# Encoder trunk on 8 cores: the front end rebuilt around one ordered pass over x

**Profiler page.** How to read it: one execution, slowest core, us unless ns; L and a number is a source line. 1 busy time by engine, 2 the same in 40 slices (tenths; PEclk the granted TensorE clock), 3 DMA queues, 4 the chain that set the end, 5 groups by cost and what they waited for, 6 DMA issues and landing times.

```text
span 2745.9 us, 46818 instructions; the slowest of 8 cores (2741.9 to 2745.9 us)
## 1 busy us (share of the span) xinstructions
PE 2500.4 (91%) x18780; PEld 1658.4 (60%) x18780; DVE 1199.9 (44%) x2042; ACT 922.3 (34%) x1379; POOL 135.8 (5%) x225
## 2 busy tenths in 40 slices
PE   4779894389999999999999999999999999999996
PEld 1248542155767777666666666666666666666664
DVE  2362355372433333432322123556446536635644
ACT  3221211315777767772111123642112202201233
POOL 0000000020000000000000000000000000000002
PEclk8789997699999999999999999999999999999998
DMA  7131213220000010012745474234534434445445
GB/s 218 62 64 30 37 31 79 82 47 15 8 8 5 8 31 8 5 21 43 139 85 116 100 154 77 47 61 74 89 63 78 84 66 76 82 78 92 77 72 123
DMA packets 37793, 180.93 MB, mean 66 GB/s; under 512 B 3664, under 2 KB 11216, under 8 KB 29904
## 3 DMA queue, kind: packets, MB, share of 16 engines
q0 software_dynamic: 28944, 131.94, 28.3%
q1 hardware_dynamic: 8640, 46.01, 5.3%
HBM read 301.46 MB, written 8.40 MB: 113 GB/s over the span
## 4 chain that ended last, share of the span: by engine, by line
PE 86%; DVE 6%; ACT 3%; DMA 2%; issue 1%; DVEq 0%; ACTq 0%; SPq 0%
PE ps L757 22%; PE ps L769 11%; PE ps L635 8%; PE ps L577 7%; PE ps L552 4%; PE ps L642 4%; PE ps L654 4%; PE ps L435 4%; PE ps L413 4%; PE ps L399 3%; PE ps L558 2%; PE ps L560 2%; PE ps L451 2%; ACT n_sq L799 1%; DVE n_rstd L1067 1%
## 5 line engine op out<-in xcount | busy, mean ns | idle before, releaser
L757 PE MATMUL ps<-h,wslg 128*128 128x342 bf16 (+1 forms) x4224 | 615.8, 308 | 0.0
L757 PEld LDWEIGHTS ps<-h,wslg 128*128 128x128 bf16 x4224 | 409.4, 97 | 205.4
L899 ACT ACTIVATE pT<-ps 128x768 bf16<-128x768 f32 (+1 forms) x576 | 414.4, 740 | 154.0 <-PE ps L552 80.8
L1024 ACT ACTIVATE cbuf<-ubuf,cst 128x1025 f32<-128x1025 f32 x88 | 109.3, 1242 | 550.9 <-DVE ubuf L1063 550.9
L769 PE MATMUL ps<-aT,wslg 128*128 128x342 bf16 (+3 forms) x1848 | 270.0, 308 | 0.0
L769 PEld LDWEIGHTS ps<-aT,wslg 128*128 128x128 bf16 x1848 | 179.1, 97 | 89.8
L635 PE MATMUL ps<-hq,wslg 128*128 128x342 bf16 (+1 forms) x1440 | 224.2, 308 | 0.0
L577 PE MATMUL ps<-dv,pT 128*128 128x129 bf16 (+1 forms) x2304 | 193.8, 220 | 17.2 <-DVE dd L1213 17.2
L577 PEld LDWEIGHTS ps<-dv,pT 128*128 128x128 bf16 (+1 forms) x2304 | 160.6, 105 | 57.0 <-issue 26.3
L552 PE MATMUL ps<-dqm,dk 128*128 128x384 bf16 (+1 forms) x768 | 175.1, 310 | 11.3 <-ACT pT L899 6.2
L635 PEld LDWEIGHTS ps<-hq,wslg 128*128 128x128 bf16 x1440 | 139.5, 97 | 69.4
(11 more groups left out here) (222 smaller groups left out, 2903.8 us busy)
## 6 DMA issues: line engine op xcount, KB each, us to landing
wslg<-wflat POOLq DMA_DIRECT2D x103, 512.0 KB, 5.2
wslg<-wflat POOLq DMA_DIRECT2D x23, 1024.0 KB, 12.8
wslg<-wflat POOLq DMA_DIRECT2D x28, 704.0 KB, 6.3
wsl<-wflat POOLq DMA_DIRECT2D x17, 1024.0 KB, 10.1
xblk<-xkv SPq DMA_DIRECT2D x4, 4096.0 KB, 15.6
xqb<-xqn SPq DMA_DIRECT2D x3, 2736.0 KB, 10.4
...
```

What stands on the lines that cost most here:

```text
L757: m = pe.matmul(ps[:, b, 0:n], lhsT=wv[:, kc, :], rhs=h3[:, kc, c0:c0 + n], start=kc == 0, stop=kc == KC - 1)
L899: act.activation(out=pT[:, u % 4, :, 0:n], in_=ps[:, u % 2 * 2:u % 2 * 2 + 2, 0:n], func=AF.Exp, scale=float(64.0 ** -0.5 if kind == "d" e ...
```

**Timings so far.**

- time, median of 3 runs: 2749.45 us (2748.27 to 2955.4)
- profiled execution, its own time: 2747.45 us
- span of its slowest core: 2745.9 us (all cores 2741.9 to 2745.9)
- mean granted TensorE clock: 0.958 on that core, 0.958 to 0.959 on all
- busy: TensorE, VectorE, ScalarE: 2500.4 us (91%), 1199.9 us (44%), 922.3 us (34%)
- chain that ended last, by engine: PE 86%, DVE 6%, ACT 3%, DMA 2%, issue 1%

**Reference program.**

```python
def rms_norm(x, g):
    y = x * lax.rsqrt(jnp.mean(x * x, axis=-1, keepdims=True) + EPS)
    return y * g

def hybrid_mixer(h, ...):
    z = h @ w_in
    c_q, c_kv, k_pe, dq, dk, dv, gate_logits = jnp.split(z, _in_split_points(), axis=-1)
    q = rms_norm(c_q, g_q_norm) @ w_uq          # 8 heads of 128 + 64 (rope)
    kv = rms_norm(c_kv, g_kv_norm) @ w_ukv      # 8 heads of 128 + 128
    k_pe = apply_rope(k_pe, cos_m, sin_m)
    y_a = mla_attention(...) @ w_o_mla
    dq = apply_rope(dq, cos_d, sin_d)           # 8 heads x 2 x 64
    dk = apply_rope(dk, cos_d, sin_d)
    o = rms_norm(diff_attention(dq, dk, dv, lam), g_diff_sub) * (1.0 - lam_init)
    y_b = o @ w_o_diff
    g_a, g_b = jnp.split(jax.nn.sigmoid(gate_logits), 2, axis=-1)
    return (g_a * y_a + g_b * y_b) @ w_out

x = x + hybrid_mixer(rms_norm(x, g_mix_norm), ...)   # D = 2048, SEQ = 2048, BATCH = 4
x = x + memory_cross_attention(rms_norm(x, g_cross_norm), rms_norm(mem, g_mem_norm), ...)
x = x + conv_ffn(rms_norm(x, g_ffn_norm), w_up, conv_w, conv_b, w_down)   # FFN 5632
return rms_norm(x, g_final)
```

**Modification.** The tokens of a core are reordered on the host: its 1025 queries come first, then the other keys, so one `h` serves keys and queries. `h` is now x times the gain only, without the root mean square; it is kept in two tiles, `hA` (queries, with a copy of one column) and `hB`. The squares are summed over the 16 chunks on VectorE, one matmul with ones finishes the sum, and the root (logarithm and exponential) is multiplied in afterwards: into the cosine and sine tables, per token into `dv` as ScalarE copies it out, into `ckv` together with its own root, and into `cq`'s norm, `qn` and the gates. x comes in 16 pieces of 1 MB through five slots. The order on TensorE becomes `ckv` and half of `dv` by block, the other half of `dv`, `kpe`, `dk`, `dq`; the second reading of the queries, its norm and its tables are gone. `dv` has tiles of 512 columns instead of two of 256, its weights two loads of 2 MB (in SBUF), and `dq`'s PSUM banks go from two to six. Later tiles move by a few bytes to KB.

```diff
...
 def weight_blocks():
 
     blocks = [(("ckv", b), "w_in", 0, KC, C_CKV + b * 256, 256) for b in range(2)]
-    blocks += [(("dv", b), "w_in", 0, KC, C_DV + b * 256, 256) for b in range(4)]
+    blocks += [(("dva",), "w_in", 0, KC, C_DV, 512), (("dvb",), "w_in", 0, KC, C_DV + 512, 512)]
     blocks += [(("kpe",), "w_in", 0, KC, C_KPE, 64)]
     blocks += [(("dk", b), "w_in", 0, KC, C_DK + b * 256, 256) for b in range(4)]
     blocks += [(("dq", b), "w_in", 0, KC, C_DQ + b * 256, 256) for b in range(4)]
...
+    hA = at(B, "hA", [128, KC, Q], BF16)
+    hB = at(B + 32832, "hB", [128, KC, 1024], BF16)
+    hq = hA
+
+    ckvn = at(B + 65600, "ckvn", [128, 4, T], BF16)
+    kpe = at(B + 81984, "kpe", [128, T], BF16)
...
+    xst = [at(B + p, "xst%d" % i, [128, 4, 512], F32) for i, p in enumerate((86080, 94400, 102720, 111040, 195200))]
...
+    wckv = at(B + 146048, "wckv", [128, 2, 4096], BF16)
+    wdva = at(B + 162432, "wdva", [128, 1, 8192], BF16)
+    wdvb = at(B + 178816, "wdvb", [128, 1, 8192], BF16)
...
 
+    def x_slot(blk, i):
+
+        return ((0, 1, 2, 3), (4, 1, 2, 3), (4, 2, 3, 4), (3, 4, 3, 4))[blk][i]
+
...
                 emptied[bank2] = (DVE, ("rope_sin", r))
 
             pw.wait_ge(DVE.sem, DVE.at("ones"))
-            for blk in range(4):
-                norm("n1", blk, KC, 512, n1_sq, blk % 2)
+
+            def h_at(kc, t0, n):
+
+                return hA[:, kc, t0:t0 + n] if t0 < 1024 else hB[:, kc, t0 - 1024:t0 - 1024 + n]
+
+            tiles = list(range(6))
+
+            def ckv_tiles(blk, ccs, chunk_first=False):
+
+                t0 = blk * 512
+                for cc in ccs:
+                    bank_of["ckv", blk, cc] = turn_of(tiles)
+                    loaded(("ckv", cc // 2))
+                order = [(kc, cc) for kc in range(KC) for cc in ccs] if chunk_first else [(kc, cc) for cc in ccs for kc in range(KC)]
+                for kc, cc in order:
+                    wv = weights(("ckv", cc // 2), KC, 256)
+                    b = bank_of["ckv", blk, cc]
+                    pw.wait_ge(DVE.sem, DVE.at("h", blk, kc))
+                    m = pe.matmul(ps[:, b, 0:512], lhsT=wv[:, kc, cc % 2 * 128:cc % 2 * 128 + 128], rhs=h_at(kc, t0, 512),
+                                  start=kc == 0, stop=kc == KC - 1)
+                    if kc == KC - 1:
+                        m.then_inc(MM.sem, MM.up("ckv", blk, cc))
+                        emptied[b] = (DVE, ("ckvn", blk, cc))
+
+            def x_sum(blk):
+                claim(6)
+                pw.wait_ge(DVE.sem, DVE.at("accb", blk))
+                pe.matmul(ps[:, 6, 0:512], lhsT=ones[:, :], rhs=accb[:, blk % 2, :], start=True,
+                          stop=True).then_inc(MM.sem, MM.up("x_sum", blk))
+                emptied[6] = (DVE, ("vxe", blk))
+
+            def ckv_sum(blk):
+                claim(7)
                 for cc in range(4):
-                    loaded(("ckv", cc // 2))
-                    wv = weights(("ckv", cc // 2), KC, 256)
-                    b = turn_of([2, 3, 4, 5])
-                    for kc in range(KC):
-                        pw.wait_ge(DVE.sem, DVE.at("hkv", blk, kc))
-                        m = pe.matmul(ps[:, b, 0:512], lhsT=wv[:, kc, cc % 2 * 128:cc % 2 * 128 + 128],
-                                      rhs=hkv[:, kc, blk * 512:(blk + 1) * 512], start=kc == 0, stop=kc == KC - 1)
-                    m.then_inc(MM.sem, MM.up("ckv", blk, cc))
-                    emptied[b] = (ACT, ("ckv", blk, cc))
-            for g in range(4):
-                norm("n2", g, 4, 512, n1_sq, g % 2)
-            for cb in range(4):
-                loaded(("dv", cb))
-                wv = weights(("dv", cb), KC, 256)
-                for tp in range(8):
-                    b = turn_of([2, 3, 4, 5])
-                    for sub in range(2):
-                        tc = tp * 2 + sub
-                        for kc in range(KC):
-                            m = pe.matmul(ps[:, b, sub * 256:(sub + 1) * 256], lhsT=hkv[:, kc, tc * 128:(tc + 1) * 128],
-                                          rhs=wv[:, kc, :], start=kc == 0, stop=kc == KC - 1)
-                    m.then_inc(MM.sem, MM.up("dv", cb, tp))
-                    emptied[b] = (ACT, ("dv", cb, tp))
-            loaded(("kpe",))
-            wv = weights(("kpe",), KC, 64)
+                    pw.wait_ge(ACT.sem, ACT.at("ckv_sq", blk, cc))
+                    m = pe.matmul(ps[:, 7, 0:512], lhsT=ones[:, :], rhs=ckv_sq[:, cc, :], start=cc == 0, stop=cc == 3)
+                m.then_inc(MM.sem, MM.up("ckv_sum", blk))
+                emptied[7] = (DVE, ("ckv_w", blk))
+
+            def dv_tile(half, tc):
+
+                name = ("dva",) if half == 0 else ("dvb",)
+                loaded(name)
+                wv = weights(name, KC, 512)
+                b = bank_of["dv", half, tc] = turn_of(tiles)
+                for kc in range(KC):
+                    pw.wait_ge(DVE.sem, DVE.at("h", tc // 4, kc))
+                    m = pe.matmul(ps[:, b, 0:512], lhsT=h_at(kc, tc * 128, 128), rhs=wv[:, kc, :], start=kc == 0,
+                                  stop=kc == KC - 1)
+                m.then_inc(MM.sem, MM.up("dv", half, tc))
+                emptied[b] = (ACT, ("dv", half, tc))
+
+            ckv_tiles(0, (0, 1), True)
+            ckv_tiles(0, (2, 3))
+            x_sum(0)
+            ckv_tiles(1, (0, 1))
+            ckv_sum(0)
+            ckv_tiles(1, (2, 3))
+            x_sum(1)
+            dv_tile(0, 0)
+            dv_tile(0, 1)
+            ckv_sum(1)
+            for tc in range(2, 8):
+                dv_tile(0, tc)
+            for blk in (2, 3):
+                ckv_tiles(blk, range(4))
+                x_sum(blk)
+                dv_tile(0, blk * 4)
+                dv_tile(0, blk * 4 + 1)
+                ckv_sum(blk)
+                dv_tile(0, blk * 4 + 2)
+                dv_tile(0, blk * 4 + 3)
+            for tc in range(16):
+                dv_tile(1, tc)
+
+            def roped(r, wname, w0, rows, c0, n, src):
+
+                loaded(wname)
+                wv = weights(wname, KC, 64 if rows == 64 else 256)
+                b = bank_of["rope", r] = turn_of(tiles)
+                for kc in range(KC):
+                    m = pe.matmul(ps[0:rows, b, 0:n], lhsT=wv[:, kc, w0:w0 + rows], rhs=src(kc, c0, n), start=kc == 0,
+                                  stop=kc == KC - 1)
+                m.then_inc(MM.sem, MM.up("rope_full", r))
+                emptied[b] = (DVE, ("rope_cos", r))
+                rope_later(r, 6 + r % 2, rows, n, ropet)
+
             pw.wait_ge(CMAT.sem, CMAT.at("cmat"))
             for g, (c0, n) in enumerate(KG):
-                b = turn_of([2, 3, 4, 5])
-                for kc in range(KC):
-                    m = pe.matmul(ps[0:64, b, 0:n], lhsT=wv[:, kc, 0:64], rhs=hkv[:, kc, c0:c0 + n], start=kc == 0,
-                                  stop=kc == KC - 1)
-                m.then_inc(MM.sem, MM.up("rope_full", R_KPE + g))
-                emptied[b] = (DVE, ("rope_cos", R_KPE + g))
-                rope_later(R_KPE + g, 6 + g % 2, 64, n, ropet)
+                roped(R_KPE + g, ("kpe",), 0, 64, c0, n, h_at)
             for h in range(8):
-                loaded(("dk", h // 2))
-                wv = weights(("dk", h // 2), KC, 256)
                 for g, (c0, n) in enumerate(KG):
-                    r = R_DK + h * 4 + g
-                    b = turn_of([2, 3, 4, 5])
-                    for kc in range(KC):
-                        m = pe.matmul(ps[:, b, 0:n], lhsT=wv[:, kc, h % 2 * 128:h % 2 * 128 + 128],
-                                      rhs=hkv[:, kc, c0:c0 + n], start=kc == 0, stop=kc == KC - 1)
-                    m.then_inc(MM.sem, MM.up("rope_full", r))
-                    emptied[b] = (DVE, ("rope_cos", r))
-                    rope_later(r, 6 + g % 2, 128, n, ropet)
-            rope_rest()
-            for g in range(3):
-                norm("n3", g, KC, QG[g][1], n3_sq, g % 2)
+                    roped(R_DK + h * 4 + g, ("dk", h // 2), h % 2 * 128, 128, c0, n, h_at)
+            pw.wait_ge(DVE.sem, DVE.at("h_halo"))
             for h in range(8):
-                loaded(("dq", h // 2))
-                wv = weights(("dq", h // 2), KC, 256)
                 for g, (c0, n) in enumerate(QG):
-                    r = R_DQ + h * 3 + g
-                    b = turn_of([5, 6])
-                    for kc in range(KC):
-                        pw.wait_ge(DVE.sem, DVE.at("hq", g, kc))
-                        m = pe.matmul(ps[:, b, 0:n], lhsT=wv[:, kc, h % 2 * 128:h % 2 * 128 + 128],
-                                      rhs=hq[:, kc, c0:c0 + n], start=kc == 0, stop=kc == KC - 1)
-                    m.then_inc(MM.sem, MM.up("rope_full", r))
-                    emptied[b] = (DVE, ("rope_cos", r))
-                    rope_later(r, 7, 128, n, ropet)
+                    roped(R_DQ + h * 3 + g, ("dq", h // 2), h % 2 * 128, 128, c0, n, lambda kc, c0, n: hA[:, kc, c0:c0 + n])
```

(291 more changed lines are left out.)

165 lines of the change are left out of this document (51 added, 114 removed).

**Outcome.** Faster: a run takes 5.8% less time than it did.

The changed kernel takes 2590.6 us (2590.2 and 2591.0) against 2749.5 us before: 0.9422 of the time of before, 95% interval 0.9405 to 0.9438, so about 159 us less. The forecast was 2555 us with a range of 2532 to 2583 us: the direction was right, the gain was forecast 36 us too large, and the time lies 8 us above the range.

The account below looks back on a forecast made before the run. TensorE, held by the norms until dq at 543.76 us, would need 306 us of dense work plus 45 to 50, so dq near 353 us: 190 us saved, about 7 more behind it, perhaps 2 lost; net 195, 2555 us, range 2532 to 2583.

Parts of the forecast that it names:

- that term: Between the last dk product and dq: the gap of 100 us goes.
- the work behind `dq` does not swell: After dq's start: TensorE's work is left alone; root's product on 96 gate tiles, about 0.5 us each, is off the path.
- The wait behind the first `dq` tiles: Behind dq's first tiles: about 7 us more saved at a wait, as these tiles had only two banks.
- what the new front adds to its dense work: Before dq: the late start, block 1 on VectorE and the order of freed banks add 45 to 50 us.
- Its dense work: TensorE before dq: ckv 58, dv 116, kpe 15, dk about 117 us, together 306 us.
- at arrival speed: Block 0 of ckv: starts near 10 us, runs as x arrives on a low clock, ends near 33 us, some 8 late.
- 15 us here, all to VectorE: Block 1: VectorE's multiplies, wide additions and roots take 20 to 25 us a block, losing about 15 us more.
- its way to a slower kernel: Front saves only 130 us, x sharing DMA with 6 MB of weights; gate tiles expose 192 us: 2811 us; slower 0.01.
- three waits of 5 us for banks that `ckv`'s root frees: Front, three blocks: the order in which banks come free costs about 5 us each, as ckv's banks wait for its root.
- the forecast's main brake: Block 1 is held by VectorE: per block 16 multiplies, 8 wide additions and the roots, 20 to 25 us.

Follow-up runs that it names:

- the single pass alone: Kernel before, with only the tokens reordered and dq reading the keys' h (second reading, norm and tables of the queries gone): 0.9638 of before, 2649.4 and 2649.6 us.

**Why the forecast had the direction and not the size.**

**Main cause of the gain, shown.** The changed kernel takes 0.942 of the time of before, 159 us less, and 100 us of it come from one part: the queries' tokens are among the keys, so the second reading of them, their second norm and their second tables are gone. With this part alone in the old kernel the time was 0.964 of before (0.961 to 0.967), and `dq` started at 445.6 instead of 543.8 us. In the gap of before TensorE was busy 17 of 100 us at a mean granted clock of 0.56, between its two levels of 1.2 and 2.4 GHz; the new kernel has 133 us of work in the last 133 us ahead of `dq` and a granted clock of 1.00. The forecast counted 100 us for this, and that term was right. The other 59 us are what the rest of the change is worth by difference, and its parts were not tried one by one. The claim that the work behind `dq` does not swell was right too: gates and their products took 326.1 us before and after. The wait behind the first `dq` tiles went by the forecast amount (7 us forecast; the first scores gained 7.7 us on the start of `dq`, cq's slightly longer norm included), but not for the forecast reason. The forecast put it down to `dq` having only two PSUM banks. With the single pass alone and still two banks the wait was gone too (the first scores gained 6.8 us on the start of `dq`): it had been VectorE, still at the norm of the queries. That this number came out is luck.

**The step that failed: what the new front adds to its dense work.** The forecast put the start of `dq` at 353 us; it came at 390 us. Its dense work was sized well enough (tiles of 16 products follow each other every 27.63 / 8 = 3.45 us in the second half of `dv`, against the 3.62 us used). What it added for starting and waiting, 45 to 50 us, was too small, in three places that make up 35 of the 37 us, and most of it in the first 84 us.

- *Block 0 (the first 512 tokens), 12.6 us.* It was to start near 10 us "at arrival speed" and end near 33 us. It started at 22.55 us, when the first `ckv` weights landed, and ended at 45.6 us. The forecast reckoned with the first piece of x and forgot that a product also wants its weights. But the start alone is not the cause: with the `ckv` weights sent ahead of the later pieces of x (and `dv`'s held back) the first product came 6 us earlier (15.97 us) and block 0 ended at 45.3 us, because the pieces then came later and VectorE had to work through them without a pause. Nor is it the weights of `dv` on this core, the slowest: with them held back block 0 ended at 45.2 us. Here the time that they gave up went to x of block 1: by 34 us 5.9 MB had come through x's queue instead of 4.5. They do count on others: over the eight cores the sum of squares right behind block 0 started at 44.5 to 53.5 us, and at 42.7 to 45.0 us with those weights held back. What is left is what block 0 itself needs, 4 MB of x and 2 MB of `ckv` weights. At the measured 3.2 us for a MB of x and 5.9 us for a MB of weights this is 13 + 12 = 25 us of all DMA engines; the last piece of x was taken up at 33.6 us, and half of the tiles can run only behind it. That fewer bytes would cure it was not tried, so for block 0 the cause is argued from these sizes and not shown. A smaller part is the clock: TensorE stood until 34.3 us, the granted clock was 0.50 from 34 to 38 us, and the last 40 products took 11.4 us, against 8.6 us at the pace of 3.45 us for 16.
- *Block 1 (the next 512 tokens), 11 us.* The forecast lost 15 us here, all to VectorE; 26 us were lost (from 45.9 to 79.4 us for 7 us of products). With `dv`'s 4 MB of weights held back until they were near to being wanted, the same tiles ended at 68.5 instead of 79.4 us and the kernel took 2578.7 instead of 2590.6 us (the intervals of the ratios, 0.9358 to 0.9398 and 0.9405 to 0.9438, do not touch). So 11 us of the missing gain are loads issued at the very start for products that begin at 93 and 202 us. This held for all cores: block 1's first tiles ended at about 78.5 to 81.9 us, whether block 0 had been late or not, and at 65.0 to 68.4 us with the weights held back. The forecast had this as its way to a slower kernel, that x shares the DMA engines with 6 MB of weights, and gave it no time in the sum. How much x loses by sharing is in the packets: from 20 to 60 us the weights' queue moved 433 packets and x's queue 431, but the weights' took 76.1% of the engines' time and x's 25.4%. The Trainium skill, in the page "DMA: Bandwidth & Descriptors", section "Queues, rings and completion order", says that each DMA engine takes turns between the queues that have work, a packet at a time. The trace agrees: the packets are as many, and the queue whose packets take longer gets the larger part of the time.
- *Between 79 and 257 us, 11 us.* The forecast had three waits of 5 us for banks that `ckv`'s root frees. There were four, of 3.9, 3.3, 6.0 and 3.3 us (16.4 together), a wait of 3.7 us for squares on ScalarE, about 5 us of sums of squares on TensorE that it left out, and 6 us more for three runs of products behind such waits (2.7 of them behind the longest, where the granted clock was 0.50 for 5 us). The denser tiles gave back 7 us; about 2 us of this stretch are not accounted for. The banks were sized rightly; the terms beside them were missing. This part is read from the trace and was not tried by itself.

**What was not the cause.** VectorE's work on a block was the forecast's main brake. With seven of eight wide additions left out (about 30 us of VectorE's time) the kernel took 2584.3 us, 6 us less, and with the weights of `dv` held back too 2572.3 us, 6 us under the run that had all additions (one execution each). The wait of VectorE for the root of block 0, 8.6 us with `dv`'s weights held back, looked like a cause as well; with the order turned round so that it was gone, block 1 started at 37.3 instead of 49.2 us, ran into waits of 5.1 and 3.8 us for its own pieces, and the kernel took 2576.4 us, 2 us less, which the intervals do not separate from nothing; `dq` started no earlier.

**The end.** The last stores are issued 161.2 us earlier, and the kernel ends 157.2 us earlier: from the last issue to the end of the span it is 19.8 us instead of 15.8. It was 20 us too in the kernel before with the single pass alone (2627.64 to 2647.6 us). Over the eight cores this stretch takes 15.3 to 17.6 us before and 17.4 to 19.8 us in the changed kernel. Why, stays open; no experiment was made on it.
